# Folding a sequence DFT by even and odd symmetry before the table matmuls

### What is the reference?

```python
def fourier_mixer(u, w, b):
    ug = u.reshape(B, S, 4, 128)
    f = jnp.fft.fftn(ug, axes=(1, 3), norm="ortho").real
    y = jnp.einsum('bsgc,gcd->bsgd', f, w) + b
    return y.reshape(B, S, 512)

h = rms_norm(x, norm_mix_g)
p = h @ w_in                           # 1024 -> 2048
y_f = fourier_mixer(p[..., :512], fourier_w, fourier_b)
y_a = diff_attention(q, k, v, ...)     # from p[..., 512:]
x = x + concatenate([y_f, y_a]) @ w_out
x = x + conv_ffn(rms_norm(x, norm_ffn_g), ...)
return rms_norm(x, norm_final_g)
```

### What was edited?

The projection output of all 4,096 positions is kept in `pfA`. After the last chunk, for each group, the positions n and 4096 - n are added and subtracted (the second operand is read backwards); the sums are put into the upper half of `pfA`, the differences into the lower. Position 2048 goes through `spc` into the slot that the sine part of position 0 leaves free. The channel DFT then runs over 16 blocks instead of 32, after the loop, and `AB`, the tables and the sequence matmuls have 16 blocks.

```diff
-    tbl_d = din("tbl", [4, 32, 128, 1024], BF16)
-    tblh_d = din("tblh", [128, 32 * 4], BF16)
+    tbl_d = din("tbl", [4, 16, 128, 1024], BF16)
+    tblh_d = din("tblh", [128, 16 * 4], BF16)
...
-            pfT = [AR.alloc([4, 512], BF16) for _ in range(2)]
+            pfA = AR.alloc([4, SEQ], BF16)
+            tmpU = AR.alloc([2048], BF16)
+            spc = AR.alloc([4], BF16)
...
-            AB = AR.alloc([32, 4, 256], BF16)
+            AB = AR.alloc([16, 4, 256], BF16)
...
-                    S.op("act", lambda e, g=g, pb=pb: e.copy(out=pfT[sc % 2][:, g, :], in_=bank(pb)),
-                         reads=["ps%d" % pb], writes=[("pfT", sc % 2, g)])
-                for blk in (range(4) if half == 1 else ()):
+                    S.op("act", lambda e, g=g, pb=pb: e.copy(out=pfA[:, g, sc * 512:(sc + 1) * 512], in_=bank(pb)),
+                         reads=["ps%d" % pb], writes=[("pfA", g, sc)])
+                for blk in ():
...
+        if kind == "F":
+            def rev_ap(ap3, start, count):
+                v = ap3[:, start:start + 1]
+                pairs = [list(x) for x in v.ap]
+                pairs[-1] = [-pairs[-1][0], count]
+                return bass.AP(v.tensor, v.offset, pairs)
+            for g in range(4):
+                kg = [("pfA", g, sc) for sc in range(8)]
+                P = pfA[:, g, :]
+                S.op("dve", lambda e, P=P: e.tensor_tensor(out=tmpU[:, 0:2047], in0=P[:, 1:2048], in1=rev_ap(P, 4095, 2047), op=ALU.add),
+                     reads=kg + [("P1", g)], writes=["tmpU"])
+                S.op("dve", lambda e, P=P: e.tensor_tensor(out=P[:, 1:2048], in0=P[:, 1:2048], in1=rev_ap(P, 4095, 2047), op=ALU.subtract),
+                     reads=kg, writes=[("Um", g), ("P1", g)])
+                S.op("act", lambda e, P=P, g=g: e.copy(out=spc[:, g:g + 1], in_=P[:, 2048:2049]), reads=kg + [("Um", g), ("P2", g)],
+                     writes=[("spc", g)])
+                S.op("act", lambda e, P=P: e.copy(out=P[:, 2048:2049], in_=P[:, 0:1]), reads=kg + [("spc", g)], writes=[("Up0", g), ("P2", g)])
+                S.op("dve", lambda e, P=P: e.tensor_copy(out=P[:, 2049:4096], in_=tmpU[:, 0:2047]), reads=["tmpU", ("Um", g), ("spc", g)],
+                     writes=[("Up", g)])
+            for kc in range(16):
+                pb = 2 + 2 * (kc % 2)
+
+                def mm3(e, kc=kc, pb=pb):
+                    for g in range(4):
+                        c0_ = pb * 512 + g * 256
+                        e.matmul(ps[:, c0_:c0_ + 128], lhsT=pfA[:, g, 2048 + kc * 128: 2048 + (kc + 1) * 128], rhs=ccsc_s[:, 0:128],
+                                 start=True, stop=True)
+                        ins = e.matmul(ps[:, c0_ + 128:c0_ + 256], lhsT=pfA[:, g, kc * 128:(kc + 1) * 128], rhs=ccsc_s[:, 128:256],
+                                       start=True, stop=True)
+                        if kc == 0:
+                            ins = e.matmul(ps[0:1, c0_ + 128:c0_ + 256], lhsT=spc[:, g:g + 1], rhs=ccsc_s[:, 0:128],
+                                           start=True, stop=True)
+                    return ins
+                S.op("pe", mm3, reads=[("Um", g) for g in range(4)] + [("Up", g) for g in range(4)] + [("Up0", g) for g in range(4)]
+                     + [("spc", g) for g in range(4)] + ["ccsc"], writes=["ps%d" % pb, "ps%d" % (pb + 1)])
+                if kc % 2 == 0:
+                    S.op("dve", lambda e, kc=kc, pb=pb: e.tensor_copy(out=AB[:, kc, :, :].rearrange("p a b -> p (a b)"), in_=bank(pb, 2)),
+                         reads=["ps%d" % pb, "ps%d" % (pb + 1)], writes=[("AB", kc)])
+                else:
+                    S.op("act", lambda e, kc=kc, pb=pb: e.copy(out=AB[:, kc, :, :].rearrange("p a b -> p (a b)"), in_=bank(pb, 2)),
+                         reads=["ps%d" % pb, "ps%d" % (pb + 1)], writes=[("AB", kc)])
...
     for jt in range(4):
-        for kc in range(32):
+        for kc in range(16):
...
-                    ins = e.matmul(bank(g), lhsT=AB[:, kc, g, 128:256], rhs=tb[slot][:, 1, :], start=False, stop=(kc == 31))
+                    ins = e.matmul(bank(g), lhsT=AB[:, kc, g, 128:256], rhs=tb[slot][:, 1, :], start=False, stop=(kc == 15))
...
         for g in range(4):
-            for kc in range(32):
+            for kc in range(16):
```

More of the change, by code:

```diff
@@ L410, in mm2 @@
                             ins = e.matmul(ps[:, pb * 512 + g * 256: pb * 512 + (g + 1) * 256],
-                                           lhsT=pfT[sc % 2][:, g, blk * 128:(blk + 1) * 128], rhs=ccsc_s,
+                                           lhsT=pfA[:, g, blk * 128:(blk + 1) * 128], rhs=ccsc_s,
                                            start=True, stop=True)
                         return ins
-                    S.op("pe", mm2, reads=[("pfT", sc % 2, g) for g in range(4)] + ["ccsc"],
+                    S.op("pe", mm2, reads=["ccsc"],
                          writes=["ps%d" % pb, "ps%d" % (pb + 1)])
@@ L494, in build @@
     fwb = AR.alloc([4, 128], BF16)
-    tblh_s = AR.alloc([32, 2, 2], BF16)
+    tblh_s = AR.alloc([16, 2, 2], BF16)
     NT = 6
@@ L535, in mmdh @@
                 ins = e.matmul(bank(6)[:, g * 2:(g + 1) * 2], lhsT=AB[:, kc, g, 128:256], rhs=tblh_s[:, kc, 1, :],
-                               start=False, stop=(kc == 31))
+                               start=False, stop=(kc == 15))
         return ins
-    S.op("pe", mmdh, reads=[("AB", kc) for kc in range(32)] + ["tblh"], writes=["ps6"])
+    S.op("pe", mmdh, reads=[("AB", kc) for kc in range(16)] + ["tblh"], writes=["ps6"])
     S.op("dve", lambda e: e.tensor_copy(out=fTh.rearrange("p a b -> p (a b)"), in_=bank(6)[:, 0:8]), reads=["ps6"], writes=["fTh"])
@@ L1067, in _core_tables @@
     tsn = (-np.sin(ang) / 64.0).astype(np.float32)
-    tbl = np.zeros((4, 32, 128, 2, 512), NPBF)
+    tc = tc[:2048].copy()
+    tsn_full = tsn
+    tsn = tsn_full[:2048].copy()
+    tsn[0, :] = (np.cos(ang[2048]) / 64.0).astype(np.float32)
+    tbl = np.zeros((4, 16, 128, 2, 512), NPBF)
     for jt in range(4):
         cs = slice(1 + jt * 512, 1 + (jt + 1) * 512)
[L1071 to L1075, removed]
+        tbl[jt, :, :, 0, :] = tc[:, cs].reshape(16, 128, 512).astype(NPBF)
+        tbl[jt, :, :, 1, :] = tsn[:, cs].reshape(16, 128, 512).astype(NPBF)
+    tblh = np.zeros((128, 16, 2, 2), NPBF)
+    tblh[:, :, 0, :] = np.transpose(tc[:, [0, 2049]].reshape(16, 128, 2), (1, 0, 2)).astype(NPBF)
+    tblh[:, :, 1, :] = np.transpose(tsn[:, [0, 2049]].reshape(16, 128, 2), (1, 0, 2)).astype(NPBF)
     hmask = np.array([[1.0 if qh == 1 else 0.0], [1.0 if qh == 0 else 0.0]], np.float32)
     return dict(bt=np.ascontiguousarray(bt.reshape(4, 128, 4096)), cb=np.ascontiguousarray(cb.reshape(128, 640)),
-                bth=np.ascontiguousarray(bth.reshape(128, 512)), tbl=np.ascontiguousarray(tbl.reshape(4, 32, 128, 1024)),
-                tblh=np.ascontiguousarray(tblh.reshape(128, 128)), hmask=hmask)
+                bth=np.ascontiguousarray(bth.reshape(128, 512)), tbl=np.ascontiguousarray(tbl.reshape(4, 16, 128, 1024)),
+                tblh=np.ascontiguousarray(tblh.reshape(128, 64)), hmask=hmask)
 _CACHE = {}
```

### What does the profiler show before the change?

The page is one execution under the profiler, slowest core; times in us unless marked ns, Lnnn a source line. Parts: engine busy times, 40 slices in busy tenths (PEclk is TensorE's granted clock), DMA queues, the critical chain, the costliest instruction groups (busy, mean ns, idle before and its releaser), DMA issues.

```text
span 1893.5 us, 33867 instructions; the slowest of 8 cores (1865.9 to 1893.5 us)
## 1 busy us (share of the span) xinstructions
PE 1592.3 (84%) x11824; PEld 836.5 (44%) x11824; DVE 863.5 (46%) x1572; ACT 952.7 (50%) x1454; POOL 104.0 (5%) x140
## 2 busy tenths in 40 slices
PE   2777799996999688788888878878888969999998
PEld 1443244443444355455554545543444434444443
DVE  3564000002454133534333453355688872499932
ACT  2432000003334389689978878972355541366621
POOL 0000100000000000000000000000022220022100
PEclk9767799997999899999999999998999999999999
DMA  8330844543322400100100010007678783377622
GB/s 183 110 112 23 177 143 142 153 142 116 110 90 67 95 2 2 46 2 1 46 1 2 1 46 1 2 2 215 193 83 98 87 95 82 114 75 72 63 67 89
DMA packets 138158, 149.09 MB, mean 79 GB/s; under 512 B 97670, under 2 KB 99206, under 8 KB 137480
## 3 DMA queue, kind: packets, MB, share of 16 engines
q1 hardware_dynamic: 39320, 111.66, 18.7%
q0 software_dynamic: 98672, 35.27, 17.0%
HBM read 165.38 MB, written 16.78 MB: 96 GB/s over the span
## 4 chain that ended last, share of the span: by engine, by line
PE 60%; DMA 12%; ACT 11%; issue 7%; DVE 7%; POOL 1%; SPq 1%; ACTq 0%; DVEq 0%; POOLq 0%
PE ps L949 10%; PE ps L693 9%; PE ps L1005 8%; DMA arena<-w_up 7%; ACT arena L648 6%; PE ps L623 6%; PE ps L511 6%; PE ps L512 6%; PE ps L398 4%; PE ps L466 3%; ACT arena L666 3%; DMA arena<-xl 3%; PE ps L425 2%; DVE arena L663 2%; PE ps L843 2%
## 5 line engine op out<-in xcount | busy, mean ns | idle before, releaser
L648 ACT ACTIVATE arena<-ps,arena 128x1024 bf16<-128x1024 f32 x416 | 422.6, 1135 | 6.4 <-PE ps L623 6.4
L693 PE MATMUL ps<-arena 128*128 128x129 bf16 x4096 | 326.6, 224 | 59.4 <-ACT arena L666 46.5
L949 PE MATMUL ps<-arena 128*128 128x512 bf16 (+1 forms) x2112 | 330.4, 310 | 22.9 <-ACT arena L957 10.9
L693 PEld LDWEIGHTS ps<-arena 128*128 128x128 bf16 x4096 | 239.3, 99 | 182.5 <-issue 182.4
L623 PE MATMUL ps<-arena 64*128 64x512 bf16 x1024 | 204.7, 390 | 59.9 <-DVE arena L663 27.3
L949 PEld LDWEIGHTS ps<-arena 128*128 128x128 bf16 x2112 | 156.5, 97 | 197.0 <-issue 32.4
L957 ACT ACTIVATE arena<-ps,arena 128x510 f32<-128x510 f32 (+1 forms) x264 | 159.7, 632 | 120.3 <-PE ps L949 95.9
L511 PE MATMUL ps<-arena 128*128 128x512 bf16 x512 | 198.5, 388 | 14.3 <-DMA arena<-tbl 14.3
L512 PE MATMUL ps<-arena 128*128 128x512 bf16 x512 | 198.5, 388 | 0.0
L663 DVE TENSOR_TENSOR arena<-ps,arena 128x512 f32<-128x512 f32 x192 | 121.5, 684 | 154.5 <-PE ps L623 126.7
L1005 PE MATMUL ps<-arena 128*128 128x512 bf16 x704 | 156.3, 386 | 15.0 <-DMA arena<-w_down 10.3
(11 more groups left out here) (92 smaller groups left out, 1384.5 us busy)
## 6 DMA issues: line engine op xcount, KB each, us to landing
arena<-xl SPq DMA_DIRECT2D x80, 512.0 KB, 4.3
arena<-tbl SPq DMA_DIRECT2D x128, 256.0 KB, 2.7
arena<-w_up POOLq DMA_DIRECT2D x88, 256.0 KB, 5.5
arena<-bt SPq DMA_DIRECT2D x4, 2048.0 KB, 8.2
x1s<-arena SPq DMA_DIRECT2D x16, 512.0 KB, 3.8
arena<-x1s SPq DMA_DIRECT2D x16, 512.0 KB, 4.3
out<-arena SPq DMA_DIRECT2D x16, 512.0 KB, 2.9
arena<-w_down POOLq DMA_DIRECT2D x22, 256.0 KB, 5.8
```

The lines of the kernel that those rows point to most:

```text
L648: S.op("act", lambda e: e.activation(out=pt[:, :, 0:W], in_=Sps[:, :, 0:W], func=AF.Exp, bias=cbc, scale=1.0), reads=[("S", p), "cb"], wri ...
L693: ins = e.matmul(o_slot(a, rows), lhsT=pt[:, m, j * 128: j * 128 + rows], rhs=Vaug[:, kl, h, 0:129], start=(kl == 0 and a % 3 == 0), stop= ...
L949: ins = e.matmul(bank(pb)[:, 0:W + 2], lhsT=wub[s_][:, dc, part * 128:(part + 1) * 128], rhs=h2T[:, dc, t0: t0 + W + 2], start=(dc == 0), ...
```

### How fast was the old version?

| what | before |
|---|---|
| time, median of 2 runs | 1900.37 us (1888.9 to 1911.84) |
| profiled execution, its own time | 1895.07 us |
| span of its slowest core | 1893.5 us |
| TensorE matmul busy | 1592.3 us (84%) |
| VectorE busy | 863.5 us (46%) |
| ScalarE busy | 952.7 us (50%) |
| HBM read | 165.38 MB |
| mean granted TensorE clock, eight cores | 0.942 to 0.958 |

### What was predicted before the run?

The prediction took the DFT stage, once started, to be bound by TensorE. Its terms, -112 - 7 - 24 - 6 + 21 + 19 = -109 us, took 1,900 to about 1,790 us, range 1,770 to 1,808 us.

### Faster or slower?

Change in run time: -5.7%.

| what | before | after |
|---|---|---|
| median of all executions | 1889.66 us (10 executions) | 1788.75 us (11 executions) |
| lowest and highest | 1882.81 to 1911.84 us | 1778.54 to 1921.57 us |
| ratio of the times | | 0.9426, 95% interval 0.9393 to 0.9458 |
| profiled execution, span of its slowest core | 1893.5 us | 1780.6 us |
| TensorE matmul busy | 1592.3 us (84%) | 1470.8 us (83%) |

The kernel became 5.74% faster. Of 1,890 us that is 108 us. In some executions the cores of one die ran at a lower granted clock, which is why the highest time after lies so far up; the ratio leaves those out, and the executions that it keeps have medians of 1,889 us before and 1,782 us after.

A forecast was written before the change was run, and what follows sets the result against it.

The forecast's parts named there:

- 512 table matmuls less: DFT stage: 512 of 1,024 table matmuls leave the part at full rate, all on the path, about 112 us less.
- halo matmuls halved: DFT stage: the halo matmuls are halved too, about 7 us less.
- channel DFT out of the projection loop: Projection pass: channel DFT and eviction leave the chain of waits, 3.4 us a chunk, 24 us less for seven chunks.
- tail of the last chunk gone: Projection pass: the tail of the last chunk goes as well, about 6 us less.
- fold, serial: Between last projection and barrier: four groups of some 6.7 us, 27 us, of which 6 hide, so 21 us more.
- 16 channel DFTs with evictions, serial: After the fold, before the barrier: 16 channel DFTs with evictions, about 1.2 us each, 19 us more.
- the parts that the forecast called untouched: Attention and the feed-forward part, behind a barrier: claimed to be untouched by the change.
- The clock of the shorter stage: DFT stage: TensorE at half clock after the idle fold, 0.22 us more per remaining matmul, about 1,903 us; thought unlikely.
- The slow start stays: DFT stage, first 60 us: 183 matmuls, slowed by table tiles sharing transfers with the next weights; claimed to stay.
- The trip to ScalarE: In the fold: half a microsecond, counted within some 6.7 us a group.

### Why was the prediction right?

The forecast was 1,790 us and the measured median 1,788.75 us. The main cause is the halved matmul count: 512 of 1,024 table matmuls left the DFT stage. From the first to the last table matmul it took 245.7 us before and 133.8 us after, 111.9 us less, in the median of the eight cores. The kernel before with nothing but half its DFT blocks left out took 1774.15 us; the changed kernel with the whole DFT put back took 1894.24 us, where the kernel before took 1888.81 us. So the halved stage brings the whole gain, and the rest of the change little or a small loss. Within the stage it is the matmuls: with each of them issued twice on the halved tables, the changed kernel took 1876.56 us, and the way from the first to the last table matmul was 233.2 us.

That 1,790 lies so close to 1,788.75 is in part luck. The forecast counted down from 1,900 us, the median of two runs; ten gave 1889.66 us. From there its 109 us less would have led to 1,781 us, and the ratio of 0.9426 gives the same. The saving is what was foreseen rightly: 109 us against 108.

Term by term, on core 3 of both profiled executions:

| term of the forecast | forecast, us | measured, us |
|---|---|---|
| 512 table matmuls less | -112 | -111.5 |
| halo matmuls halved | -7 | -2.8 |
| channel DFT out of the projection loop | -24 | -22.8 |
| tail of the last chunk gone | -6 | -5.9 |
| fold, serial | +21 | +12.6 |
| 16 channel DFTs with evictions, serial | +19 | +20.5 |

These are the times between the marks of the two traces. The last projection's eviction ends at 182.5 us before and at 159.7 us after. The first transfer of the DFT stage is issued 5.9 us after that end before, and 33.0 us after, of which the fold takes the first 12.6. The terms add up to -109.9 us. On this core the wait for the first table tile grew by 1.2 us, and its stage ends 108.7 us earlier. Its whole span fell by 98.6 us only, since what follows the stage took 1,440.5 us against 1,430.4. Such 10 us show on single cores of both traces; in the median of the eight cores the time behind the stage is 1,429.9 us before and 1,430.0 after, so the parts that the forecast called untouched cost what they did.

- **The clock of the shorter stage.** The way to no gain was a stage at half clock after the idle fold. It did not come: of the 60 us windows of the stage on core 3 the first had a granted clock of 0.83, and the second 1.00 (2.4 GHz). The kernel before showed 0.81 and 1.00 on core 2, from which the forecast read that the clock is full after 60 us. That does not hold for every core: before, cores 4 and 5 still had 0.79 and 0.81 from 250 to 310 us, and took 263.8 and 262.4 us from the first to the last table matmul. Why is open.
- **The slow start stays.** The forecast left the first 60 us as they were, because the next pass's weights share the transfers. That held: 182 matmuls, against 183, and a wait of 13.8 us for tables, against 14.3, each on its slowest core. But the start does not hang on the weight load's bytes alone. With each matmul issued twice on half the tiles, the wait fell to 6.1 us, and the last table matmul came 11.1 us sooner after the first than with as many matmuls and all tiles. The start is paced by how many table tiles the matmuls want beside the weight load; no run left the weight load out.
- **The halo term failed.** It gave 7 us for halving the matmuls of two lines with 6.9 us busy each, which is half of both added up (the forecast does not say how it came to 7). The two lines alternate on TensorE and cover the same stretch: from first to last start, 440.7 to 447.4 us before, 334.9 to 338.7 us after. Halving such a pair saves about half of one stretch.
- **The fold was mis-sized.** It was scaled from VectorE's normalisation, 1.28 us for 1,024 columns, to 2.4 us for 2,047. That operation reads float32; the fold's operands are all bf16 in SBUF, and each addition took 1.23 us, each copy 0.70 us. The trip to ScalarE, put at half a microsecond with no row behind it, took about 0.4 us. A group came to 3.75 us instead of 6.7, and 2.4 us in all, not 6, hid under the last projections. With the fold left out the kernel took 1768.32 us, a ratio of 0.9369 to the kernel before against 0.9426 with it, about 11 us. The Trainium skill, "VectorE: DVE Perf Modes", section "The perf-mode tier table (the rule you actually need)", lists for 2,048 elements in SBUF 1,224 ns for a bf16 addition of two tensors, 2,293 ns for the same in float32, and 693 ns for a bf16 copy; the trace agrees on the two in bf16, with 1,228 and 698 ns. The normalisation is also another operation than the fold's, and no run here parts the operation from the type.

The errors of halo and fold, 4 and 8 us in opposite directions, make the total look better than its parts; that too is luck.

Two other explanations were ruled out. Fewer table bytes: with a second tile loaded beside each, so that the bytes were those of before, the kernel took 1788.88 us in a single execution, and the DFT stage 147.2 us against 142.6. The bytes are worth 5 us there, and about 11 us in the start of a stage with all matmuls, not 112. A lighter projection loop: the folded pass, whole, starts the table matmuls 6.7 us later than the old one (192.9 against 186.2 us, medians of the cores; 5.2 us in another pair of traces), since what it saves in the loop it spends afterwards in the fold and the 16 channel DFTs.

### What carries over to other kernels?

Where a stage is a stream of full-rate matmuls, a halved count can be priced by count times spacing, here to within 1 us of 112; the care belongs to what pays for it. Preparation taken out of a loop and put in front of a barrier loses its cover: here 33 us in series ate all that the loop had saved. Price element work from a row of the same operation and data type, take the base from more than two runs, and never add the busy times of two lines that alternate on one engine.

### What did the runs show of the hardware?

The GB/s of the profile can't be compared across a load that converts its type. Beside the weight load, which arrives as float32 and is written as bf16, the DMA engines were fully busy at 203 to 213 GB/s; ten microseconds later, with little but table tiles, the profile shows 324 GB/s at the same share. By its queues, a full share of the weight load moved about 146 GB/s of written bytes, which is 291 GB/s of read ones, and one of table tiles 310 GB/s (estimates from 3.28 MB in 47.9% and 7.76 MB in 53.2% of 47 us). The rate of the mixed window had forecast 80 us for doubled tables that cost 4.6 us of the stage.

An operand read backwards, and starting at an odd column, took VectorE 1.23 us for 2,047 columns of bf16. No run compared that with a forward operand.
